# A two-block language model layer on one core: probability-weighted values multiplied once a head and once a head pair, exponentials ahead of slab highs, a running sum in four parts, four pool slabs split on VectorE

## The chip, the core and the metric

The kernel runs on one core of one Trainium2 chip. The number that counts is the device time of one launch in microseconds (us); the times of several launches are given with their median. The trace comes from one further launch under the hardware profiler. Its time is the span of the trace, from the first to the last instruction, and a little around it.

## The reference, cut to what matters

The input is 512 tokens of width 1024 in float32. The first block is a mixing layer (attention with two softmaxes beside a gated recurrence) and a layer of 16,384 experts; the second has a pooling mixer, a short convolution, latent attention with 16 heads, a second pooling mixer and a norm. The diff touches these parts:

```python
# first block, diff_attention: 4 heads, each with two score maps p; 16 meta tokens, then 4 blocks of 128 queries
    def block(q_blk, k_blk, v_blk, q_start):
        nq, nk = q_blk.shape[-2], k_blk.shape[-2]
        mask = jnp.arange(nk)[None, :] <= (q_start + jnp.arange(nq))[:, None]
        s = jnp.einsum('pbhqd,pbhkd->pbhqk', q_blk, k_blk).astype(jnp.float32)
        p = jax.nn.softmax(jnp.where(mask, s, neg), axis=-1)
        w = p[0] - lam * p[1]
        return jnp.einsum('bhqk,bhkv->bhqv', w.astype(v_blk.dtype), v_blk)

# first block, gla_chunk (the gated recurrence, 4 heads): the running sum of the log gates
    cum = jnp.cumsum(g, axis=2)

# first block, peer_ffn: the output of the experts (v_table has 16,384 rows of 1024)
    return jnp.einsum('nk,nkd->nd', hid.astype(xb.dtype), v_table[experts])

# second block, pool_mixer: the first product of the layer that follows the experts
    u, z = jnp.split(xn @ w_in, 2, axis=-1)

# second block, causal_block_attention (latent attention): 16 heads, 4 blocks of 128 queries
    def one_block(args):
        qn_b, qr_b, start = args
        s = (jnp.einsum('bqhd,bkhd->bhqk', qn_b, k_nope).astype(jnp.float32)
             + jnp.einsum('bqhr,bkr->bhqk', qr_b, k_rope).astype(jnp.float32)) * ATTN_SCALE
        q_idx = start + jnp.arange(Q_BLOCK, dtype=jnp.int32)
        mask = key_idx[None, :] <= q_idx[:, None]
        s = jnp.where(mask[None, None], s, jnp.float32(-1e30))
        p = jax.nn.softmax(s, axis=-1).astype(v.dtype)
        return jnp.einsum('bhqk,bkhd->bqhd', p, v)
```

All products are float32. The latent attention's output, times silu of a gate z, goes through the output projection `w_out`.

## The kernel before, in words

Activations stay on the chip, transposed: features on the 128 partitions, tokens on the free axis, as (feature tile, token). Weights come from memory as slabs of 128 x 1024 through a ring of four buffers, `slot`. A product with weights is done in float32 accuracy as three products of rounded halves (`product`, lines 307 to 311): each slab is cut into a high half, `whi`, which ScalarE copies (`slab_high`, L1755), and the rest, `wlo`, which either GpSimd subtracts (`split_slab`, L937) or VectorE (`slab_low`, L2349). Which of the two cuts a slab stands in a table made by `_low_counts` (line 101). Results leave the banks of the accumulator (`psA`, called `ring_banks` in the trace, and `psB`, called `work_banks`) by copies on ScalarE (`take`, L1912). The attention's own products (scores, transposes, values) are plain float32 products, and each of them shows as two records in the trace, except those on the bf16 mask.

Nothing reorders instructions. Each engine has its own hand-written list, and semaphores tie the lists together; so an instruction that waits holds all those behind it on its engine. SyncE's queue issues the slab transfers, ScalarE's queue a few small ones.

**Mixing.** There are 16 steps n = 4 h + i, for head h and query block i. TensorE's list in a step is: a `filler` (a tile of the projections `rq`, `ri` or `rg`, 24 products, by the table `FILL`), then `weigh(n - 1)` (L1293 for the key blocks, L1294 for the meta keys, 2 (i + 2) records), which adds the values times the turned weights of the step before; in steps 5 to 11 one `level` of the recurrence (L1308, 32 records); `turn(n)` (L1283, L1284), which transposes the weights of step n; and `scores(n + 1)` (L1254, mask L1258). Beside it, VectorE takes the maxima (L2614, L2616); ScalarE the exponentials (`exps`, L1952); VectorE the reciprocal sums, the scaling by lambda and the difference of the two maps, `wgt` (L2623 to L2631). `turn` waits for `wgt`. ScalarE copies the turned weights into `wT` (L1987, L1988), and after the fourth block of a head the finished values out of the accumulator (`take_attention`, L1973). The values of a query block may be weighed only when these copies are done, and `wT` has one buffer, so the copy of step n waits for `weigh(n - 1)`. In steps 5 to 11 VectorE also makes the keys of a level (`lev`: a difference, L2657 and L2658, then a product, L2665 and L2666), with an exponential by ScalarE between. Ahead of that stands the running sum `cum`, one scan over all four heads (L2638, 128 x 2112), after the weights of step 0. At the start ScalarE's list is: logarithm of the gates, high half of `rq` slab 0, copies of the values `av`, high halves of `rq` slabs 1 and 2, the exponentials of step 0, the high half of `rq` slab 3. GpSimd subtracts the low halves of the four `rq` slabs in that order, then clears a buffer (L968).

**End of the experts.** The 128 key tiles run in 32 groups of four. For each group VectorE makes the low halves of four tiles of expert values (`v_low`, L2973), and TensorE multiplies them (L309 to L311). After the last group VectorE adds two partial sums (`y_sum`). GpSimd, whose list has come free, cuts slabs 0 to 6 of `pin0`, the first weights of the pooling layer.

**Latent attention.** Eight pairs of heads, four query blocks each, make 32 steps s = 4 p + n. TensorE's list in step s: `scores(s + 1)` for both heads (L1615 on the 128 latent features, L1618 on the 64 rotated ones, mask L1620), in blocks 0 and 1 a head tile of a later pair, `turn(s)` (L1631), another head tile (a value tile in blocks 2 and 3), from step 26 on products of the output projection, and last `mla_weigh(s)` (L1644, 4 (n + 1) records of 128 columns), which multiplies the values with the turned probabilities `mpT`. VectorE takes the maxima (L3192) and their negatives (L3194), ScalarE the exponentials (L2278, with the row sums), VectorE the reciprocals (L3199) and the scaling (L3202), ScalarE copies the turned probabilities (`copy_turned`, L2286), in blocks 2 and 3 ahead of the next step's exponentials. The accumulator holds the scores of one step only, so `scores(s + 1)` waits for the exponentials of step s. At the end of a pair VectorE multiplies the result with the gate (`mla_gate`, L3207) and cuts it in halves (`mla_split`, L3212, L3214). Ahead of the pairs, ScalarE copies the eight rotated query tiles (`qrope`), issues the transfers that swap their halves (`swap_halves`, L1780, four after tile 3 and four after tile 7), and makes the high halves of the first head slabs between them.

The two weighings that the diff rewrites, before:

```python
                for kb in range(i + 1):
                    pe.matmul(o, av[:, kb, h * P:(h + 1) * P], wT[:, kb, :], start=(kb == 0), stop=False)
                pe.matmul(o, av[:, TT, h * P:(h + 1) * P], wT[:, TT, :], start=False, stop=True).then_inc(a_o, 1)
...
                    for kb in range(n + 1):
                        mm = pe.matmul(psA[:, 2 + e, n * P:(n + 1) * P], vh[p // 2 % 2][:, kb, (2 * p + e) % 4, :],
                                       mpT[:, e, kb, :], start=(kb == 0), stop=(kb == n))
```

## Time and profile before

| what | value |
|---|---|
| median of three launches | 3090.19 us (3089.02 to 3092.47) |
| the profiled launch | 3093.18 us, span 3091.4 us |
| mean granted clock of TensorE | 0.996 of full speed |
| TensorE products (PE) | 3044.5 us busy, 98%, 15,919 records |
| VectorE (DVE) | 2047.7 us, 66% |
| ScalarE (ACT) | 1169.7 us, 38% |
| GpSimd (POOL) | 747.7 us, 24% |
| DMA | 541.28 MB, mean 175 GB/s |

In the rows, L12 is line 12 of the kernel, `out<-in` names the tiles written and read, and "x3" counts instructions that stand together. A figure in square brackets is the time for which the engine sat idle before that row, and behind the arrow stands what ended the idle time. PE is TensorE; ACTq and SPq are the DMA issues on the queues of ScalarE and SyncE. The columns of a timeline are start, time from the start of the first to the end of the last instruction of the row, engine, line, operation, tiles, shapes and count, in us. Products are pipelined, so their records overlap. TensorE's granted clock (PEclk) is 1.0 at 2.4 GHz and 0.5 at 1.2 GHz.

### The profile page before, as it was taken

To read this page: it belongs to the slowest core of one execution; us is meant where nothing else is said; L and a number is where in the kernel's file an instruction comes from. 1 tells how busy PE (TensorE), PEld (TensorE's weight loads), DVE (VectorE), ACT (ScalarE), POOL (GpSimd) and SP (SyncE) were. 2 spreads that over 40 slices of the span, in tenths; PEclk is the share of its full clock that TensorE was granted. 3 is DMA by queue.
4 is the path that set the end of the run, shared out by engine and by line. 5 is a ranking of instruction groups with operands and counts; after the bars stand their busy time and mean duration, and the time that the engine had idled before them with its cause. 6 is when DMAs were issued, how large, how long until landed. Compare 5 with 4: busy or idle time off the path is not lost.

```text
span 3091.4 us, 42447 instructions
## 1 busy us (share of the span) xinstructions
PE 3044.5 (98%) x15919; PEld 2600.3 (84%) x15919; DVE 2047.7 (66%) x3454; ACT 1169.7 (38%) x1674; POOL 747.7 (24%) x419
## 2 busy tenths in 40 slices
PE   8999999999999999999999999999999999999998
PEld 7688889999999988888888888888887867788887
DVE  6685549998899679888866665444444354446663
ACT  4354344354555433333333223333324344323322
POOL 2302434433333334444320002000003421240000
PEclk9999999999999999999999999999999999999999
DMA  5301336589999999999913323333322321123222
GB/s 163 91 28 42 102 134 204 170 274 350 344 356 356 351 386 391 390 376 386 367 60 95 95 89 102 95 97 99 96 95 92 102 72 35 48 96 95 95 89 96
DMA packets 182859, 541.28 MB, mean 175 GB/s; under 512 B 17728, under 2 KB 59968, under 8 KB 181824
## 3 DMA queue, kind: packets, MB, share of 16 engines
q1 hardware_dynamic: 127040, 376.58, 35.8%
q0 software_dynamic: 36864, 134.23, 11.5%
q10 hardware_dynamic: 18816, 28.62, 2.8%
q8 instruction: 86, 1.41, 0.2%
q14 instruction: 53, 0.43, 0.0%
HBM read 481.92 MB, written 52.69 MB: 173 GB/s over the span
## 4 chain that ended last, share of the span: by engine, by line
PE 87%; DVE 6%; DMA 3%; ACT 2%; issue 1%; SPq 0%; POOL 0%; ACTq 0%; DVEq 0%
PE ring_banks L309 24%; PE ring_banks L311 24%; PE ring_banks L310 24%; PE work_banks L309 2%; PE work_banks L310 2%; PE work_banks L311 2%; PE work_banks L1471 2%; PE ring_banks L1644 1%; PE work_banks L1615 1%; DMA v<-v 1%; DMA u_row<-u_rows,row_numbers 1%; DMA slot<-w 1%; DVE vlo L2973 1%; PE ring_banks L1308 1%; PE work_banks L1618 1%
## 5 line engine op out<-in xcount | busy, mean ns | idle before, releaser
L309 PE MATMUL ring_banks<-xx,wlo 128*128 128x512 f32 (+2 forms) x2704 | 1000.1, 370 | 3.9 <-DVE wlo L2349 1.6
L311 PE MATMUL ring_banks<-xx,whi 128*128 128x512 f32 (+2 forms) x2704 | 991.1, 367 | 0.0
L310 PE MATMUL ring_banks<-xx,whi 128*128 128x512 f32 (+2 forms) x2256 | 819.6, 363 | 0.0
L1755 ACT ACTIVATE whi<-slot 128x1024 fp32r<-128x1024 f32 x427 | 451.7, 1060 | 901.0 <-DMA slot<-w 575.5
L937 POOL TENSOR_TENSOR wlo<-slot,whi 128x1024 fp32r<-128x1024 f32 x155 | 381.5, 2469 | 1402.5 <-ACT whi L1755 1372.3
L309 PEld LDWEIGHTS ring_banks<-xx,wlo 128*128 128x128 f32 x2704 | 509.2, 188 | 68.5 <-DVE wlo L2349 1.8
L311 PEld LDWEIGHTS ring_banks<-xx,whi 128*128 128x128 f32 x2704 | 509.0, 188 | 63.6
L310 PEld LDWEIGHTS ring_banks<-xx,whi 128*128 128x128 f32 x2256 | 424.8, 188 | 47.1 <-issue 0.2
L2349 DVE TENSOR_TENSOR wlo<-slot,whi 128x1024 fp32r<-128x1024 f32 x272 | 331.9, 1223 | 176.7 <-ACT whi L1755 166.5
L2137 ACT ACTIVATE vhi<-v 128x1024 fp32r<-128x1024 f32 x128 | 135.6, 1062 | 312.2 <-DMA v<-v 310.7
L959 POOL DMA_INDIRECT v_row<-v,row_numbers x128 | 190.8, 1491 | 239.6 <-DVE row_sum L2924 196.9
L950 POOL DMA_INDIRECT u_row<-u_rows,row_numbers x128 | 168.2, 1314 | 303.9 <-DVE u_row L2831 278.4
L309 PE MATMUL ring_banks<-vhi,glo 128*128 128x512 f32 x512 | 200.2, 391 | 4.4 <-DVE vlo L2973 3.8
L310 PE MATMUL ring_banks<-vlo,ghi 128*128 128x512 f32 x512 | 199.9, 390 | 0.0
L311 PE MATMUL ring_banks<-vhi,ghi 128*128 128x512 f32 x512 | 199.7, 390 | 0.0
L2831 DVE SCALAR_TENSOR_TENSOR u_row<-u_row,token_rows 128x1024 f32<-128x1024 f32 x128 | 153.8, 1237 | 11.3 <-DMA u_row<-u_rows,row_numbers 11.2
L2924 DVE SCALAR_TENSOR_TENSOR row_sum<-v_row,row_weights,row_sum 128x1024 f32<-128x1024 f32 x126 | 154.9, 1279 | 0.0
L2973 DVE TENSOR_TENSOR vlo<-v,vhi 128x1024 fp32r<-128x1024 f32 x128 | 154.6, 1270 | 0.0
L309 PEld LDWEIGHTS ring_banks<-vhi,glo 128*128 128x128 f32 x512 | 96.4, 188 | 26.0 <-issue 5.9
L311 PEld LDWEIGHTS ring_banks<-vhi,ghi 128*128 128x128 f32 x512 | 96.5, 189 | 20.2
L310 PEld LDWEIGHTS ring_banks<-vlo,ghi 128*128 128x128 f32 x512 | 96.5, 189 | 19.9
L2557 DVE TENSOR_TENSOR hT<-hT,ring_banks 128x512 f32<-128x512 f32 x32 | 22.0, 686 | 132.8 <-PE ring_banks L311 132.7
(515 smaller groups left out, 4759.4 us busy)
## 6 DMA issues: line engine op xcount, KB each, us to landing
slot<-w SPq DMA_DIRECT2D x301, 512.0 KB, 3.6
slot<-u SPq DMA_DIRECT2D x128, 512.0 KB, 5.1
v<-v SPq DMA_DIRECT2D x128, 512.0 KB, 8.5
gates<-stage SPq DMA_DIRECT2D x47, 512.0 KB, 9.3
early<-early ACTq DMA_DIRECT2D x120, 192.0 KB, 5.2
gbuf<-gates SPq DMA_DIRECT2D x30, 768.0 KB, 9.3
ge<-early SPq DMA_DIRECT2D x30, 768.0 KB, 12.2
hT<-xT SPq DMA_DIRECT2D x8, 256.0 KB, 6.7
```

Source lines behind the costliest of these rows:

```text
L309: pe.matmul(out, w[1], x[0], start=start, stop=False)
L310: pe.matmul(out, w[0], x[1], start=False, stop=False)
L311: return pe.matmul(out, w[0], x[0], start=False, stop=stop)
L937: pool.tensor_tensor(w_lo, slot[s % RING], w_hi.bitcast(F32), ALU.subtract).then_inc(split, 1)
L950: pool.indirect_dma_start(u_row[s % U_RING], None, a["u_rows"], bass.IndirectOffsetOnAxis(ap=row_at[:, s:s + 1], axis=0)).then_inc(r_l[s % ...
L959: pool.indirect_dma_start(v_row[s % V_RING], None, a["v"].rearrange("g p (r d) -> (g p r) d", r=4), bass.IndirectOffsetOnAxis(ap=row_at[:, ...
L1755: act.activation(whi[s % RING], slot[s % RING], ACT.Copy).then_inc(whr, 1)
L2137: act.activation(vhi[b][:, r, :], vbuf[b][:, r, :], ACT.Copy).then_inc(p_vh, 1)
L2349: dve.tensor_tensor(w_lo, slot[s % RING], w_hi.bitcast(F32), ALU.subtract).then_inc(split_v_, 1)
L2831: dve.scalar_tensor_tensor(row, row, 1.0, xt, ALU.mult, ALU.mult, accum_out=row_hid[:, s:s + 1]).then_inc(r_use, 1)
L2924: dve.scalar_tensor_tensor(total, row, row_w[:, s:s + 1], total, ALU.mult, ALU.add).then_inc(r_use, 1)
L2973: dve.tensor_tensor(vlo[b][:, r, :], vbuf[b][:, r, :], vhi[b][:, r, :].bitcast(F32), ALU.subtract).then_inc(p_vs, 1)
```

## The change

The values of a head are multiplied with the weights once, after the head's fourth query block, and those of a pair of latent heads once, after the pair's fourth block. One product per key block then covers all later query blocks: 512, 384, 256 and 128 columns, and in the mixing 512 for the meta keys. The turned weights of a head stay in a buffer of their own (`weightsT`, `metaT`; `mpT` grows), laid over other tiles, and the semaphores count heads and pairs in place of steps. ScalarE copies the turned probabilities of a pair in two instructions in place of one. The high half of `rq` slab 0 moves ahead of the logarithm, those of slabs 1 and 2 behind the exponentials of step 0. The running sum is four scans, one a head, behind the maxima of steps 1 to 4. Slabs 0 to 3 of `pin0` are cut by VectorE at the end of the experts, and the addition of the two partial sums moves to the start of the last group. Ahead of the latent heads the copy of a query tile and the issue of the swaps change places with the high halves of two head slabs. A small table (`rcnt`) is moved to another place.

```diff
--- before.py
+++ after.py
@@ -108,6 +108,7 @@
...
             by_vector = (who and not (name in ("pin0", "cin", "pin1") and slab < start + 7) or
+                         name == "pin0" and slab < start + RING or
                          name == "ri" and slab == start + 3 or
@@ -242,6 +243,7 @@
...
 FIRST_LEVEL = 5
+KEY_STEP = 400
 G_COPIES = 2 * GLA_LEVELS + HEADS
@@ -444,7 +446,8 @@
...
         wgt = region("wgt", TM)
-        wT = region("wT", TT + 1, P)
+        metaT = region("metaT", T)
+        weightsT = [over(f"weightsT{h}", place["gate" if h < HEADS - 1 else "kT"], TT * KEY_STEP + TT * P) for h in range(HEADS)]
         tiny = region("tiny", 4, 2)
...
@@ -759,6 +763,23 @@
...
+        def probs_turned(e, queries, keys):
+
+            if e == 0:
+                return mpT[:, queries, keys, :]
+            if isinstance(queries, slice):
+                return mpT[:, keys, queries.start + 1:queries.stop + 1, :]
+            return mpT[:, keys, queries + 1, :]
+
+        def turned_keys(h, kb):
+
+            k0 = kb * (KEY_STEP + P)
+            return weightsT[h][:, k0:k0 + (TT - kb) * P]
+
+        def turned_queries(h, i):
+
+            return weightsT[h][:, i * P:i * P + (i + 1) * KEY_STEP].rearrange("p (k c) -> p k c", c=KEY_STEP)[:, :, 0:P]
+
         def pick(parts, *index):
@@ -989,9 +1010,10 @@
...
                 fetch_v(s)
-            for name in ("pin0", "cin"):
-                for x in range(7):
-                    split_slab(SLAB_AT[name] + x)
+            for x in range(RING, 7):
+                split_slab(SLAB_AT["pin0"] + x)
+            for x in range(7):
+                split_slab(SLAB_AT["cin"] + x)
             split_slabs(SLAB_AT["mlat"], SLAB_AT["pin1"] - SLAB_AT["mlat"])
@@ -1283,15 +1305,13 @@
...
-            def weigh(n):
-                h, i = divmod(n, TT)
-                pe.wait_ge(a_c, n + 1)
-                if i == 0 and h:
+            def weigh(h):
+                pe.wait_ge(a_c, TT * (h + 1))
+                if h:
                     pe.wait_ge(a_oc, h)
-                o = psA[:, 3, i * P:(i + 1) * P]
-                for kb in range(i + 1):
-                    pe.matmul(o, av[:, kb, h * P:(h + 1) * P], wT[:, kb, :], start=(kb == 0), stop=False)
-                pe.matmul(o, av[:, TT, h * P:(h + 1) * P], wT[:, TT, :], start=False, stop=True).then_inc(a_o, 1)
+                for kb in range(TT):
+                    pe.matmul(psA[:, 3, kb * P:T], av[:, kb, h * P:(h + 1) * P], turned_keys(h, kb), start=(kb == 0), stop=False)
+                pe.matmul(psA[:, 3, :], av[:, TT, h * P:(h + 1) * P], metaT, start=False, stop=True).then_inc(a_o, 1)
@@ -1328,8 +1348,8 @@
...
                     filler(*part)
-                if n:
-                    weigh(n - 1)
+                if n and n % TT == 0:
+                    weigh(n // TT - 1)
                 if 0 <= lv < GLA_LEVELS:
@@ -1351,7 +1371,7 @@
...
-            weigh(HEADS * TT - 1)
+            weigh(HEADS - 1)
             filler("rg", 3, 0, 8)
@@ -1631,19 +1651,19 @@
...
-            def mla_weigh(s):
-
-                p, n = divmod(s, TT)
-                if n == 0 and p:
+            def mla_weigh(p):
+
+                if p:
                     pe.wait_ge(m_z, p)
-                if n == 0 and p % 2 == 0:
+                if p % 2 == 0:
                     pe.wait_ge(out_, TILE_AT["mhead"] + HEAD_TILE_N["v", 2 * p + TT - 1] + 1)
-                pe.wait_ge(m_c, s + 1)
+                pe.wait_ge(m_c, TT * (p + 1))
                 for e in range(2):
-                    for kb in range(n + 1):
-                        mm = pe.matmul(psA[:, 2 + e, n * P:(n + 1) * P], vh[p // 2 % 2][:, kb, (2 * p + e) % 4, :],
-                                       mpT[:, e, kb, :], start=(kb == 0), stop=(kb == n))
-                    if s == STEPS - 1 and e == 0:
+                    for kb in range(TT):
+                        mm = pe.matmul(psA[:, 2 + e, kb * P:T].rearrange("p (a b) -> p a b", b=P),
+                                       vh[p // 2 % 2][:, kb, (2 * p + e) % 4, :], probs_turned(e, slice(kb, TT), kb),
+                                       start=(kb == 0), stop=(kb == TT - 1))
+                    if p == PAIRS - 1 and e == 0:
                         mm.then_inc(m_v0, 1)
@@ -1692,7 +1712,8 @@
...
                     out_product(x)
-                mla_weigh(s)
+                if n == TT - 1:
+                    mla_weigh(p)
             for x in range(OUT_AT_STEP[STEPS - 1].stop, len(OUT_ORDER)):
@@ -1930,17 +1951,14 @@
...
             take_values(0)
+            slab_high(SLAB_AT["rq"])
             act.wait_ge(s_f, 1)
             act.activation(cum, cum, ACT.Ln).then_inc(s_g, 1)
-            slab_high(SLAB_AT["rq"])
             for t in range(1, TT):
...
             act.activation(av[0:M, TT, :], psB[0:M, 3, :], ACT.Copy).then_inc(out_, 1)
-            for r in (1, 2):
-                slab_high(SLAB_AT["rq"] + r)
-
@@ -1968,12 +1986,13 @@
...
-            def take_attention(n):
-                act.wait_ge(a_o, n + 1)
-                act.activation(mixed[:, n // TT, :], psA[:, 3, :], ACT.Copy).then_inc(a_oc, 1)
+            def take_attention(h):
+                act.wait_ge(a_o, h + 1)
+                act.activation(mixed[:, h, :], psA[:, 3, :], ACT.Copy).then_inc(a_oc, 1)
             exps(0)
-            slab_high(SLAB_AT["rq"] + 3)
+            for r in (1, 2, 3):
+                slab_high(SLAB_AT["rq"] + r)
             for n in range(HEADS * TT):
@@ -1982,10 +2001,10 @@
...
                 act.wait_ge(a_t, n + 1)
-                if n:
-                    act.wait_ge(a_o, n)
-                act.activation(wT[:, 0:i + 1, :], psB[:, 3, 0:(i + 1) * P].rearrange("p (a b) -> p a b", b=P), ACT.Copy)
-                act.activation(wT[:, TT, :], meta_turned(i), ACT.Copy).then_inc(a_c, 1)
+                if i == 0 and h:
+                    act.wait_ge(a_o, h)
+                act.activation(turned_queries(h, i), psB[:, 3, 0:(i + 1) * P].rearrange("p (a b) -> p a b", b=P), ACT.Copy)
+                act.activation(metaT[:, i * P:(i + 1) * P], meta_turned(i), ACT.Copy).then_inc(a_c, 1)
                 if n == FIRST_LEVEL + GLA_LEVELS + 1:
@@ -1997,9 +2016,9 @@
...
                 if n == HEADS * TT - 1:
-                    take_attention(n)
+                    take_attention(h)
                 elif n and i == 0:
-                    take_attention(n - 1)
+                    take_attention(h - 1)
                 if n in FILLED:
@@ -2253,18 +2272,19 @@
...
                 take(qrope[:, t, :], TILE_AT["mqr"] + t)
+                if t in (4, 7):
+                    slab_high(head0 + t // 3)
                 if t % 4 == 3:
...
                     swap_halves(rope_halves[:, t - 3:t + 1, :], qrope[:, t - 3:t + 1, :], s_swap[t // 4])
-                if t in (4, 6):
-                    slab_high(head0 + t // 2 - 1)
             slab_high(head0 + 3)
...
                     act.wait_ge(s_rope, 2 * HEADS + 9)
-                    act.wait_ge(m_v, max(8 * (i // TT - 1), 1))
+                if x == "v" and i >= 2 * TT:
+                    act.wait_ge(m_v, 2 * (i // TT - 1))
                 dst = (qh[:, i % 4, :] if x == "q" else kh[:, i % 4, :] if x == "k" else
@@ -2279,12 +2299,14 @@
...
             def copy_turned(s):
-                n = s % TT
+                p, n = divmod(s, TT)
                 act.wait_ge(m_t, s + 1)
-                if s:
-                    act.wait_ge(m_v, s)
-                act.activation(mpT[:, :, 0:n + 1, :], psB[:, 2:4, 0:(n + 1) * P].rearrange("p e (a b) -> p e a b", b=P),
-                               ACT.Copy).then_inc(m_c, 1)
+                if n == 0 and p:
+                    act.wait_ge(m_v, p)
+                for e in range(2):
+                    mm = act.activation(probs_turned(e, n, slice(0, n + 1)),
+                                        psB[:, 2 + e, 0:(n + 1) * P].rearrange("p (a b) -> p a b", b=P), ACT.Copy)
+                mm.then_inc(m_c, 1)
@@ -2631,11 +2653,12 @@
...
-            def sums():
-                dve.wait_ge(s_g, 1)
-                dve.wait_ge(s_tab3, 32)
-                cflat = cum.rearrange("p h t -> p (h t)")
-                dve.tensor_tensor_scan(cflat, reset, cflat, 0.0, ALU.mult, ALU.add).then_inc(g_cs, 1)
+            def sums(h):
+                if h == 0:
+                    dve.wait_ge(s_g, 1)
+                    dve.wait_ge(s_tab3, 32)
+                dve.tensor_tensor_scan(cum[:, h, :], reset[:, h * TM:(h + 1) * TM], cum[:, h, :], 0.0,
+                                       ALU.mult, ALU.add).then_inc(g_cs, 1)
@@ -2689,12 +2712,10 @@
...
                 weights(n)
-                if n == 0:
-                    sums()
                 if n == FILLED_FIRST["ri"]:
...
                 if lv == -1:
-                    dve.wait_ge(g_cs, 1)
+                    dve.wait_ge(g_cs, HEADS)
                 if lv == 0:
@@ -2712,6 +2733,8 @@
...
                     maxima(n + 1)
+                if n < HEADS:
+                    sums(n)
                 if lv == -1:
@@ -2988,6 +3011,9 @@
...
             for g in range(GROUPS):
+                if g == GROUPS - 1:
+                    dve.wait_ge(r_use, 2 * SLOTS)
+                    dve.tensor_tensor(y_sum[0], y_sum[0], y_sum[1], ALU.add).then_inc(r_use, 1)
                 if g > 1:
@@ -3003,8 +3029,8 @@
...
                     use(s)
-            dve.wait_ge(r_use, 2 * SLOTS)
-            dve.tensor_tensor(y_sum[0], y_sum[0], y_sum[1], ALU.add).then_inc(r_use, 1)
+            for r in range(RING):
+                slab_low(SLAB_AT["pin0"] + r)
             dve.wait_ge(r_kept, 32)
@@ -3203,7 +3229,7 @@
...
             def mla_gate(p):
-                dve.wait_ge(m_v, TT * (p + 1))
+                dve.wait_ge(m_v, p + 1)
                 dve.tensor_tensor(mz[:, 2 * p:2 * p + 2, :], psA[:, 2:4, :], mz[:, 2 * p:2 * p + 2, :], ALU.mult).then_inc(m_z, 1)
...
```

## Rows read from the trace of the kernel before

**Rows 1.** The page, the chain that ended last: shares of the span by engine.
```profile
PE 87%; DVE 6%; DMA 3%; ACT 2%; issue 1%; SPq 0%; POOL 0%; ACTq 0%; DVEq 0%
```

**Rows 2.** Waits of TensorE: what it waited for, us in total, times, longest.
```profile
PE work_banks L1283 <- DVE wgt L2631: 4.0, 1, 4.0
PE ring_banks L309 <- DVE vlo L2973: 3.8, 3, 2.7
PE ring_banks L309 <- ACT qrope L1912: 2.9, 1, 2.9
PE ring_banks L1644 <- ACT mpT L2286: 1.6, 1, 1.6
```

**Rows 3.** Windows: us, busy PE, PEld, DVE, ACT, POOL, then PEclk, DMA share, GB/s.
```profile
124.00:131.00 7.00, 6.16 (x18) 4.26 (x19) 6.00 (x5) 1.34 (x6) 0.29 (x1) 0.51 0.00 0
1561.00:1565.00 4.00, 4.00 (x11) 3.18 (x12) 3.12 (x1) 0.00 (x0) 2.04 (x1) 0.57 0.00 0
```

**Rows 4.** Timeline of 113 to 136 us, VectorE, GpSimd, ScalarE and one turn.
```profile
120.29 4.09 DVE L2627 TENSOR_SCALAR probs<-probs,tiny 128x144 f32<-128x144 f32 x1
...
124.70 4.55 DVE L2638 TENSOR_TENSOR_SCAN cum<-reset,cum 128x2112 f32<-128x2112 f32 x1
...
115.47 7.08 POOL L937 TENSOR_TENSOR wlo<-slot,whi 128x1024 fp32r<-128x1024 f32 x3 [0.49 <-ACT whi L1755]
...
122.50 1.79 POOL L968 MEMSET raw<- 128x2048 f32 x1
...
116.36 1.28 ACT L1952 ACT_TABLE_LOAD   x1
...
134.69 0.38 PE L1283 MATMUL work_banks<-const,wgt 128*128 128x128 f32 x2
```

**Rows 5.** Chain of waits, 158 to 232 us: start, us, what; a level of mixing.
```profile
173.62 1.14 DVE lev L2666
...
174.81 3.79 PE ring_banks L1308 x32
```

**Rows 6.** Timeline of TensorE at step 8 of the mixing, 187 to 200 us.
```profile
192.35 1.05 PE L1293 MATMUL ring_banks<-wT,av 128*128 128x128 f32 x8
...
194.19 3.79 PE L1308 MATMUL ring_banks<-lev 128*128 128x64 f32 x32 [0.56 <-DVE lev L2666]
```

**Rows 7.** Timeline of 1549 to 1570 us, GpSimd and VectorE.
```profile
1549.97 13.07 POOL L937 TENSOR_TENSOR wlo<-slot,whi 128x1024 fp32r<-128x1024 f32 x4 [21.57 <-ACT whi L1755]
...
1554.10 6.71 DVE L2973 TENSOR_TENSOR vlo<-v,vhi 128x1024 fp32r<-128x1024 f32 x2
```

**Rows 8.** Line L2973 by shape: ns minimum, median, maximum; first and last start.
```profile
L2973 DVE TENSOR_TENSOR vlo<-v,vhi x128: 1209/1219/3432, 1033.5 to 1557.4; 128x1024 fp32r<-128x1024 f32 x128
```

**Rows 9.** Timeline of 2474 to 2488 us, ScalarE and its DMA queue.
```profile
2479.74 1.06 ACT L1755 ACTIVATE whi<-slot 128x1024 fp32r<-128x1024 f32 x1 [2.70 <-DMA slot<-w]
...
2481.31 3.01 ACTq L1780 DMA_DIRECT2D rope_swapped<-qrope  x4
...
2485.33 0.58 ACT L1912 ACTIVATE qh<-ring_banks 128x512 f32<-128x512 f32 x1
```

**Rows 10.** Timeline of 2560 to 2592 us, a latent pair from its last block on.
```profile
2564.67 0.82 PE L1631 MATMUL work_banks<-const,mp 128*128 128x128 f32 x6
...
2566.72 1.50 PE L1644 MATMUL ring_banks<-mpT,vh 128*128 128x128 f32 x12
...
2567.58 0.20 ACT L2278 ACTIVATION_READ_ACCUMULATOR mp<-work_banks,mneg 128x1 f32 x1
...
2568.02 0.88 DVE L3202 TENSOR_SCALAR mp<-mp,mrec 128x512 f32<-128x512 f32 x2
2568.06 0.61 PE L1615 MATMUL work_banks<-kh,qh 128*128 128x128 f32 x4
...
2571.42 1.95 PE L1644 MATMUL ring_banks<-mpT,vh 128*128 128x128 f32 x16
...
2573.20 1.03 PE L1615 MATMUL work_banks<-kh,qh 128*128 128x256 f32 x4
```

More of the change, by code:

```diff
@@ L537, in build @@
         win = [region(f"window{x}", TM) for x in range(2)]
-        rcnt = region("rcnt", 4, M)
         pfew = region("pfew", M)
         ptmp = region("ptmp", T)
+        top[0] = COLUMNS - 9 * P // 2
+        rcnt = region("rcnt", 4, M)
         top[0] = stay
@@ L564, in build @@
         rope_halves, key_halves = over("rope_swapped", place["xn"], 8, T), over("rope_key_swapped", place["mp0"], T)
-        mpT = region("mpT", 2, TT, P)
+        mpT = region("mpT", TT, TT + 1, P)
         mmax = region("mmax", 2, 2)
@@ L3232, in _ @@
             for e in range(2):
-                dve.wait_ge(m_v0 if e == 0 else m_v, 1 if e == 0 else STEPS)
+                dve.wait_ge(m_v0 if e == 0 else m_v, 1 if e == 0 else PAIRS)
                 z = mz[:, MLA_HEADS - 2 + e, :]
```

## The prediction, on record before the changed kernel ran

> **What bounds the kernel now.** I read the page first, then who TensorE waited for, then the granted clock by stretches, then the timeline of every engine at each place that the diff touches. The page's chain of waits lies on TensorE for 87% of the span [rows 1], so an edit counts only where it changes TensorE's instructions, its waits or its clock. TensorE's list of waits is short [rows 2]; four of its lines lie where the diff works: 4.0 us on the attention weights, 2.7 us on a low half of the expert values, 2.9 us on a ScalarE copy before the latent heads, 1.6 us on the copy of turned probabilities. Two are followed by the lower of the two clock levels (1.2 instead of 2.4 GHz): the mean granted clock is 0.51 in 124 to 131 us and 0.57 in 1561 to 1565 us [rows 3]. A stretch at half clock costs half its length while TensorE has work.
>
> **Part 1, the order ahead of the first weights.** Before, the weights of step 0 reach TensorE late because one VectorE operation, normally 0.3 us, takes 4.09 us: it runs beside three GpSimd splits (7.08 us, 2.36 each) and a memset (1.79), and ends with the memset [rows 4]. In the new order the splits of `rq` slabs 1 to 3 start only after the exponentials of step 0. ScalarE's work up to the copy of the meta values is the same in sum (end 114.4 us), but the high half of `rq` slab 0 (1.05 us) is now first, so its low half is there at about 111.8 and TensorE's first filler starts at 114.5 instead of 115.1. Table load 1.28 us [rows 4] and two exponentials (0.75) end at 116.5; VectorE needs 1.15 for the weights, its scalar operation is over at 117.3, and GpSimd's next split starts at 117.5: the cover is 0.2 us. The filler (24 matmuls of 0.2285) ends at 120.0, the weights are there at 117.7: the 4.0 us wait goes, and the half clock behind it. TensorE reaches its turn of step 1 at 120.0 + 0.25 turn + 0.9 scores + 5.5 filler = 126.65 instead of 134.69 [rows 4], 8.0 us earlier, 0.44 of it because the weighing of step 0 is no longer ahead of it (that is counted in part 2).
> What is late next: the three splits and the memset now run without a gap from 117.5 to 126.4, and the maximum, the first quarter of the sum and the weights of step 1 fall into them. Quartering the sum (4.55 us before [rows 4], 1.14 each) puts each quarter under the wait for the next exponentials, which costs nothing if VectorE isn't held. If no operation is held, the weights are there in time (0); if each waits for the end of GpSimd's queue and the slab behind it, they come at 129.6 (2.9 late). Both ends for the range; I take 1.0, as one of the two held operations before got in at a boundary between splits and one didn't. Part 1: -8.0 + 0.4 + 1.0 = -6.6.
> The Trainium skill (SBUF — State Buffer, Who interferes with whom) says that a VectorE instruction with two SBUF inputs waits for a GpSimd one that reads SBUF, and that the one issued first keeps the shared ports to its end. By that rule each quarter of the sum can be held by a whole split; no row here shows a scan beside a split. Its result is rival C.
>
> **Part 2, mixing once a head.** 112 matmul records of 128 columns become 40 of 128 to 512 columns, with the same columns in sum. What changes is where they stand. Until now the weighing of the step before lay between filler and turn; it now comes after each fourth step in one piece of 3.0 us. Where TensorE is the later one, that is neutral; where VectorE is, the removed piece leaves a hole and the work is paid again later. In steps 6 to 11 the level matmuls start the moment VectorE's decayed keys are done [rows 5]: nothing is saved there. In step 8 the five matmuls from 192.35 become the whole head, so the level starts at 195.4 instead of 194.2 [rows 6]: +1.2, less 0.44 saved in step 5. Head 2 is weighed in step 12 with no filler: 3.0 instead of 1.4, +1.6. Head 3: 1.1 us of three pieces is saved before ScalarE's fixed chain to the last copies, 1.9 added behind it: +0.8. Head 0 is TensorE-bound, only the split of `ri` slab 3, now later by a quarter sum, gives back 0.4. Part 2: 0.4 + 0.8 + 1.6 + 0.8 = +3.6. Below, zero if all holes get filled; above, 5.
>
> **Part 3, pool slabs on VectorE.** The four GpSimd splits of `pin0` (13.07 us for 4) run against VectorE's last four low halves, two of which take 6.71 us [rows 7] where the median of one is 1.22 [rows 8]; TensorE waits 2.7 for them [rows 2], then runs at half clock for 3.4 us [rows 3]. With the splits behind those halves in VectorE's own queue, these end at 1549.7 + 4 x 1.24 = 1554.7, before TensorE is free (1558.2). The moved addition (1.24 us) fits VectorE's idle 3.4 us at 1544; the four splits (5 us) end at 1560, their first reader comes at 1583, and the next work in VectorE's queue at 1574. Part 3: -2.7 - 1.7 = -4.4; zero if the halves stay late.
>
> **Part 4, entry to the latent heads.** The wait of 2.9 us is for the last query copy, which stood behind a slab that ScalarE had to wait for [rows 2, 9]. It moves ahead of that slab, so TensorE starts at 2479.1 instead of 2481.3. But the first head's copy is still behind the slab's arrival, the four DMA issues on ScalarE's queue (3.0 us) and the next slab: 2479.74 + 1.06 + 3.01 + 1.05 = 2484.9 instead of 2485.33 [rows 9]. TensorE's third head tile waits for it, so the hole moves from before the first tile to before the third (2482.6 to 2485.5). I count 0: -1.1 if the clock stays up, +0.6 if it falls behind the new hole as it fell behind the old one. Behind it, the weighing of step 1 no longer waits for its copy (1.6 us [rows 2]); scores that wait for the exponentials take most of that: -0.7.
>
> **Part 5, latent values once a pair.** In pairs 0 to 5 the scores of step 3 end at 2564.67 (the turn starts). TensorE then has the turn and a value tile (to 2566.72) and the weighing of 12 records (1.34 us, to 2568.06) before the next scores [rows 10]. Those must wait for step 3's exponentials, which end at 2567.58 + 0.20 = 2567.78. With the weighing gone, TensorE is there at 2566.72 and waits; the copy ahead of these exponentials, now two instructions, adds 0.1. So of 1.34 us only 0.1 is saved, and the 1.34 are paid again at the end of the pair: +1.23 a pair, 7.4 for six. VectorE's scaled probabilities (2568.90 [rows 10]) hold the next turn just as long, so it can't be won back there. The split copy in step 3 delays the weighing by 0.1: 0.6. Pair 6 has output products in the hole: 0. Pair 7 loses most of the pieces of its steps 1 and 2 in the same way, +1.8. Sum +9.8; lower end 4 (half of each hole), upper end 11.
> **The matmuls themselves.** 320 records in the latent part become 128, and 112 in the mixing 40. Four records of 128 columns take 0.61 us, of 256 columns 1.03 [rows 10]: 0.82 ns a column, and at most 0.05 us fixed a record. By the old weighing (1.34 / 12 = 0.1117 a record of 128) the fixed part is 0.0065. New: 40,960 columns x 0.82 + 128 x 0.0065 = 34.4 against 35.7; mixing 12.0 against 12.5. -1.8; ends -2.9 and +5.
>
> **Sum.** -6.6 + 3.6 - 4.4 - 0.7 + 0 + 9.8 - 1.8 = -0.1 us. The profiled execution took 3093.18 us (span 3091.4 and 1.8 around it), 3.0 above the median of the runs, 3090.19; applied to the median: 3090.1 us.
>
> **Rivals.** A measurement of this kernel can tell about 0.2%, 6.2 us, from no change.
> A, the forecast, 3090.1, by itself 3086 to 3095: chance 0.45.
> B, the holes close: the latent holes of part 5 and those of part 2 cost little, because TensorE gets there later than the rows say (wider matmuls, more switching), and the gains of parts 1 and 3 stay. For it: the margins are about a microsecond in thousands of instructions. Against it: the scores' wait for the exponentials stands in the code, and both its ends in [rows 10]. Without 70% of the 13.4 us: 3080.7. Chance 0.19.
> C, GpSimd keeps VectorE in step 1: 2.9 us late instead of 1.0, and the clock falls behind that hole for 3.0: +4.9, 3095.0. For it: the 4.09 us row. Against: ScalarE's wait for the slab behind leaves gaps in GpSimd's queue. Chance 0.16.
> D, on the slower side: the clock falls behind the holes of the latent pairs. A hole of 1.2 us would be followed by 3.4 us at half clock: +1.7 in each of six pairs, 3100.3. It decides from the length of hole at which the clock falls: the 2.7 and 4.0 us waits are followed by the half clock, the 1.6 us wait on the turned copy isn't [rows 2, 3]. Chance 0.13.
> E, the change doesn't do what it says in part 3 (the low halves stay late for another reason, as ScalarE's four slab highs in the same stretch): +4.4, 3094.5. Chance 0.07.
>
> **How the numbers follow.** Faster by over 0.2% (under 3084.0) are most of B (0.16) and 0.03 of A: 0.19. Slower (over 3096.4) are D, 0.03 of C and 0.02 of A: 0.18. The rest, 0.63, is within 0.2%. The range reaches into B and D until 0.2 is left out: 3082 to 3099.
>
> **What would show it.** Part 1: no TensorE wait for `wgt` near 120 us and clock 1.0 in 115 to 140; a wait of about 1 us at the turn of step 1. Part 2: the first level matmuls of step 8 start a microsecond later after their scores than before. Part 3: no `vlo` wait at the last group, clock 1.0 behind it, GpSimd idle there. Part 4: TensorE's wait on `qrope` under 1 us and a new one on `qh` of 2 to 3 us. Part 5: a TensorE wait of 1.1 to 1.3 us before the one-block scores (`work_banks<-kh,qh`, 128 columns) of six pairs, and 24.6 us a pair becoming 25.9. The prediction is wrong if those pair waits are missing, if the clock falls in the latent pairs, or if the wide weighing of a pair takes less than 4.1 or more than 5 us.

## The result, and the profile after

The changed kernel takes 3098.69 us in the median of 7 launches (3097.30 to 3103.08); the kernel before takes 3090.19 us. The ratio is 1.0031, with a 95% interval of 1.0022 to 1.0041: 8.5 us slower, where 3090.1 us and no change were forecast. The profiled launch took 3100.46 us with a span of 3098.7 us.

First, what ended last and what TensorE waited for. The page's chain by engine, after:

```profile
PE 91%; DVE 4%; DMA 2%; ACT 2%; issue 1%; ACTq 0%; SPq 0%; POOL 0%; DVEq 0%
```

TensorE's waits after (line waited for: us in total, times, longest):

```profile
PE work_banks L1635 <- ACT mp L2298: 8.1, 8, 1.1
PE ring_banks L1328 <- DVE lev L2689: 3.6, 5, 1.1
PE work_banks L1305 <- DVE wgt L2653: 3.3, 1, 3.3
...
PE ring_banks L311 <- ACT qh L1933: 2.5, 1, 2.5
...
PE ring_banks L1313 <- ACT metaT L2007: 1.6, 2, 1.4
...
PE ring_banks L311 <- ACT qrope L1933: 0.7, 1, 0.7
```

Against [rows 2], the wait on `vlo` and the one on `mpT` are gone. The wait on `wgt` is still there, 3.3 us instead of 4.0, and now belongs to step 1. The 2.9 us on `qrope` have become 0.7 and 2.5 on `qh`. The eight waits for the exponentials of the latent pairs are new: six of 1.04 or 1.05 us before one-block scores (those of the second to the seventh pair), and 1.09 and 0.68 us before the four-block scores of the first and the last pair. In the mixing the waits for the levels have grown to 3.6 us, and a weighing now waits 1.4 us for its copies at the last head. The levels' waits before:

```profile
PE ring_banks L1308 <- DVE lev L2666: 0.7, 2, 0.6
```

The clock, by windows of the changed kernel (columns as in [rows 3]):

```profile
114.00:140.00 26.00, 22.69 (x104) 16.71 (x103) 14.37 (x19) 10.63 (x24) 14.96 (x6) 0.93 0.25 77
128.40:131.80 3.40, 3.40 (x10) 1.98 (x11) 1.41 (x3) 0.76 (x3) 0.00 (x0) 0.50 0.00 0
172.80:179.60 6.80, 6.80 (x28) 5.14 (x28) 3.00 (x4) 2.57 (x3) 0.00 (x0) 0.50 0.00 1
```

The half clock that stood behind the 4.0 us wait before (0.51 in [rows 3]) stands behind the 3.3 us wait now (0.50 from 128.4 us), and there is a second stretch in the mixing, at 172.8 us.

### The profile page after: what moved, and what is told of

Read it like the earlier page. It is cut to its first block, busy times and chain, and to the rows that moved or that the text cites. A ratio compares the mean times of both kernels' runs of the same rounds, so it can differ in the third digit from the quotient of the medians.

```text
span 3098.7 us, 41918 instructions
## 1 busy us (share of the span) xinstructions
PE 3044.5 (98%) x15655; PEld 2580.4 (83%) x15655; DVE 2042.3 (66%) x3461; ACT 1170.5 (38%) x1706; POOL 735.7 (24%) x415
## 4 chain that ended last, share of the span: by engine, by line
PE 91%; DVE 4%; DMA 2%; ACT 2%; issue 1%; ACTq 0%; SPq 0%; POOL 0%; DVEq 0%
PE ring_banks L311 25%; PE ring_banks L313 25%; PE ring_banks L312 25%; PE work_banks L311 2%; PE work_banks L312 2%; PE work_banks L313 2%; PE work_banks L1491 2%; PE ring_banks L1663 1%; PE work_banks L1635 1%; DMA slot<-u 1%; PE ring_banks L1328 1%; PE work_banks L1638 1%; PE work_banks L1651 1%; DMA slot<-w 1%; PE work_banks L1276 0%
## 5 line engine op out<-in xcount | busy, mean ns | idle before, releaser
L958 POOL TENSOR_TENSOR wlo<-slot,whi 128x1024 fp32r<-128x1024 f32 x151 | 369.8, 2456 | 1415.8 <-ACT whi L1776 1385.5
L2996 DVE TENSOR_TENSOR vlo<-v,vhi 128x1024 fp32r<-128x1024 f32 x128 | 147.9, 1216 | 0.0
```

The source lines that it names most:

```text
L958: pool.tensor_tensor(w_lo, slot[s % RING], w_hi.bitcast(F32), ALU.subtract).then_inc(split, 1)
L2996: dve.tensor_tensor(vlo[b][:, r, :], vbuf[b][:, r, :], vhi[b][:, r, :].bitcast(F32), ALU.subtract).then_inc(p_vs, 1)
```

## The experiments

Each run is timed beside the kernel before on its chip (3089.9 to 3090.2 us in the median). Times of one kernel mostly scatter by 3 to 4 us either way from launch to launch, so a difference of one or two microseconds is read from the traces, not from the times: the same stretch, between the same two instructions of TensorE, is compared in several traces.

**One part at a time.** The parts don't depend on each other, so four runs hold one part each, with the hunks of the change that belong to it.

Part 1, ScalarE's order and the sum in four:

```diff
             exps(0)
-            slab_high(SLAB_AT["rq"] + 3)
+            for r in (1, 2, 3):
+                slab_high(SLAB_AT["rq"] + r)
...
-                if n == 0:
-                    sums()
...
+                if n < HEADS:
+                    sums(n)
```

> The kernel before with part 1 alone (order ahead of the first weights, the running sum in four). Theory H (GpSimd's splits hold VectorE for as long as they stand in a row): TensorE waits about 3 us for the weights of step 1 in place of 4.0 us for those of step 0, the clock falls behind that wait for 3.4 us or more, and TensorE is only 2 to 3 us earlier at 137 us than in the kernel before: about 3087.5 us. Theory P (part 1 as predicted, the rest of the miss lies elsewhere): a wait of 1.0 us, no half clock, 6.6 us earlier: about 3083.6 us.

Measured: 3089.34 us, ratio 0.9996 (0.9986 to 1.0005). The wait for the weights of step 1 is 2.9 us, as in Theory H, and the median is nearer to H's. Its half clock is not there: in the profiled launch (3085.41 us, one of the quickest of the ten) the clock stayed up behind the wait. The first scores of the mixing, the turn of step 1, and the window behind it:

```profile
110.44 0.52 PE L1254 MATMUL work_banks<-kT,qT 64*128 64x144 f32 x4
...
127.53 0.44 PE L1283 MATMUL work_banks<-const,wgt 128*128 128x128 f32 x2 [2.88 <-DVE wgt L2629]
```

```profile
127.60:133.00 5.40, 5.40 (x27) 3.97 (x28) 3.48 (x7) 2.76 (x7) 0.28 (x1) 1.00 0.00 0
```

Part 2, mixing once a head:

```diff
-                if n:
-                    weigh(n - 1)
+                if n and n % TT == 0:
+                    weigh(n // TT - 1)
```

> The kernel before with part 2 alone (mixing values once a head). Theory H (holes and the clock behind them): the level products of steps 6 and 7 wait 0.5 to 1.1 us for VectorE, the clock falls to half in that stretch for 3.4 to 6.8 us, and with 1.2 us at step 8, 1.9 at step 12 and 2.5 at the last head the kernel is 6 to 9 us slower: 3096 to 3099 us. Theory P (prediction: +3.6 for the moved pieces, -0.5 for wider products, full clock from 140 to 280 us): 3093.3 us. Theory W (the wide products on strided columns are slow in themselves): one head's weighing takes over 4 us in place of 3.0 us, and no new wait shows.

Measured: 3094.75 us, ratio 1.0018 (1.0008 to 1.0028), between H and P. The levels wait 4.0 us in five places, but no half clock stands at 173 to 180 us. TensorE's list, turn of step 1 and last head, and the end of the last weighing before the change:

```profile
131.41 0.38 PE L1295 MATMUL work_banks<-const,wgt 128*128 128x128 f32 x2
...
257.56 2.42 PE L1303 MATMUL ring_banks<-weightsT,av 128*128 128x512 f32 x8 [1.40 <-ACT metaT L1998]
259.82 1.02 PE L1304 MATMUL ring_banks<-metaT,av 128*128 128x512 f32 x2
```

```profile
259.36 0.39 PE L1294 MATMUL ring_banks<-wT,av 128*128 128x128 f32 x2
```

The turn of step 1 is 3.3 us earlier than in [rows 4]; the last weighing ends at 260.84 us (259.82 + 1.02), where it ended at 259.75. From one to the other the mixing became 4.4 us longer, less 0.44 saved ahead of the turn: 3.9, where the forecast has 3.1 (3.6 less 0.5 for the wider products). One head takes 3.3 us (257.56 to 260.84), so the wide products aren't slow, and W falls.

Part 3, pool slabs:

```diff
+                         name == "pin0" and slab < start + RING or
...
+            for r in range(RING):
+                slab_low(SLAB_AT["pin0"] + r)
```

> The kernel before with part 3 alone (four pool slabs and the addition on VectorE). Prediction's part 3: the 2.7 us wait on vlo and the half clock behind it go, -4.4 us: 3085.8 us. Rival E (the low halves stay late for another reason): 3090.2 us and a wait on vlo of over 2 us.

Measured: 3087.19 us, ratio 0.9989 (0.9980 to 0.9999). The 2.7 us wait on `vlo` at the last group and the half clock behind it are gone. Rival E falls. From the first low half of the expert values to the first copy of a rotated query tile it takes 1426.6 to 1429.2 us in the six profiled launches with part 3 and 1430.5 to 1433.3 in the six without, 4.4 us less in the mean.

Part 5, latent values once a pair:

```diff
-                mla_weigh(s)
+                if n == TT - 1:
+                    mla_weigh(p)
```

> The kernel before with part 5 alone (latent values once a pair, two copies). Theory H (the next pair's scores wait for the exponentials whether the weighing fills that time or not): a wait of about 1.05 us in each of seven or eight pairs, a pair 1.24 us longer, full clock, +8 to +9 us: 3098.7 us. Theory W (wide products slow in themselves): the weighing of a pair takes more than 5 us and the waits don't account for the loss. If the loss of the whole change lay in the mixing only: 3090 us.

Measured: 3098.88 us, ratio 1.0028 (1.0018 to 1.0037): as much as the whole change loses, from this part by itself. From the first one-block scores to the product on `token_factor` behind the output projection TensorE takes 290.6 us in the profiled launch before, and 299.3 us both here and in the changed kernel: 8.7 us more. The waits are the same to the digit:

```profile
PE work_banks L1624 <- ACT mp L2289: 8.1, 8, 1.1
```

**Part 1 without GpSimd beside it.** VectorE makes the three low halves itself, while it has nothing to do:

```diff
+                         name == "rq" and slab > start or
                          name == "ri" and slab == start + 3 or
...
                 weights(n)
+                if n == 0:
+                    for r in (1, 2, 3):
+                        slab_low(SLAB_AT["rq"] + r)
```

> Part 1 alone, with the low halves of rq slabs 1 to 3 made by VectorE (in the 3.7 us that it waits for the scores of step 1) in place of GpSimd, so that nothing of GpSimd's stands beside the weights of step 1. Theory H (the predicted 6.6 us were lost because GpSimd's row of splits held three VectorE operations): no wait for the weights of step 1, no half clock behind it, 6 to 7.5 us faster than before: 3083 to 3084.5 us. Rival K (the loss has another cause, as the clock falling wherever the order changes, or the sum in four): still within 2 us of the kernel before, 3088 to 3090 us.

Measured: 3084.79 us, ratio 0.9982 (0.9972 to 0.9991). There is no wait and no half clock. From the first scores of the mixing to the turn of step 1, the weights of step 1 with VectorE and GpSimd, first in the changed kernel:

```profile
110.73 0.52 PE L1276 MATMUL work_banks<-kT,qT 64*128 64x144 f32 x4
...
115.26 8.12 POOL L958 TENSOR_TENSOR wlo<-slot,whi 128x1024 fp32r<-128x1024 f32 x3 [5.88 <-ACT whi L1776]
...
119.94 1.25 DVE L2660 TENSOR_TENSOR_SCAN cum<-reset,cum 128x528 f32<-128x528 f32 x1
...
121.34 2.06 DVE L2647 TENSOR_TENSOR tiny<-tiny,lamc 128x1 f32<-128x1 f32 x1
123.32 1.81 POOL L989 MEMSET raw<- 128x2048 f32 x1
123.43 1.85 DVE L2649 TENSOR_SCALAR probs<-probs,tiny 128x272 f32<-128x272 f32 x1
125.09 2.38 POOL L958 TENSOR_TENSOR wlo<-slot,whi 128x1024 fp32r<-128x1024 f32 x1
125.32 2.45 DVE L2653 SCALAR_TENSOR_TENSOR wgt<-probs,tiny 128x272 f32<-128x272 f32 x1
127.83 0.44 PE L1305 MATMUL work_banks<-const,wgt 128*128 128x128 f32 x2 [3.31 <-DVE wgt L2653]
```

and in this run, with its window of 114 to 140 us in the second fence:

```profile
110.55 0.52 PE L1255 MATMUL work_banks<-kT,qT 64*128 64x144 f32 x4
...
115.10 3.49 DVE L2348 TENSOR_TENSOR wlo<-slot,whi 128x1024 fp32r<-128x1024 f32 x3
...
121.12 0.16 DVE L2624 TENSOR_TENSOR tiny<-tiny,lamc 128x1 f32<-128x1 f32 x1
121.32 0.36 DVE L2626 TENSOR_SCALAR probs<-probs,tiny 128x272 f32<-128x272 f32 x1
121.72 0.50 DVE L2630 SCALAR_TENSOR_TENSOR wgt<-probs,tiny 128x272 f32<-128x272 f32 x1
122.51 2.39 POOL L938 TENSOR_TENSOR wlo<-slot,whi 128x1024 fp32r<-128x1024 f32 x1 [11.56 <-ACT whi L1756]
...
124.63 0.38 PE L1284 MATMUL work_banks<-const,wgt 128*128 128x128 f32 x2
```

```profile
114.00:140.00 26.00, 26.00 (x131) 20.45 (x130) 15.48 (x28) 12.98 (x28) 6.40 (x3) 1.00 0.25 76
```

Three operations that take 0.16, 0.36 and 0.50 us by themselves took 2.06, 1.85 and 2.45 us. Each began while a GpSimd operation ran and ended 0.01 to 0.3 us behind its end: the third split (123.38), the memset (125.13), the next split (127.47). In the run without them (GpSimd's memset, with no split ahead of it, runs at 109 us) TensorE is busy for 26.00 of 26.00 us. From the first scores to the turn of step 1 it takes 21.6 us in the profiled launch before the change (134.69 in [rows 4]), and 21.3 and 21.4 in parts 3 and 5 alone:

```profile
113.07 0.52 PE L1254 MATMUL work_banks<-kT,qT 64*128 64x144 f32 x4
```

It takes 17.1 us in the changed kernel, in part 1 alone and in the run with the pair in two below, and 14.1 here and in the three versions at the end, which have the same splits. So GpSimd's row costs 3.0 us there.

**Filling the place in the latent pair.** The changed kernel, weighing blocks 0 to 2 in the third step and block 3 in the fourth:

```diff
-                if n == TT - 1:
-                    mla_weigh(p)
+                if n >= TT - 2:
+                    mla_weigh(p, n == TT - 1)
```

> The changed kernel, with the latent values weighed in two pieces a pair: blocks 0 to 2 at the end of the third step (the place where TensorE waits 1.05 us for the exponentials), block 3 at the end of the fourth. The products stay wide (384 to 128 columns). Theory H (the 8.7 us of part 5 are the emptied place and nothing else): the waits before the one-block scores go, a pair is 1.2 us shorter, 3089 to 3091 us. Theory W (wide products or the two copies cost it): 3096 to 3099 us.

Measured: 3091.90 us, ratio to the kernel before 1.0010 (1.0000 to 1.0019); 6.8 us below the changed kernel. TensorE in one pair, first of the changed kernel, then of this run:

```profile
2566.77 0.68 PE L1635 MATMUL work_banks<-kh,qh 128*128 128x128 f32 x4 [1.04 <-ACT mp L2298]
...
2570.24 4.55 PE L1663 MATMUL ring_banks<-mpT,vh 128*128 128x512 f32 x16
2574.63 1.03 PE L1635 MATMUL work_banks<-kh,qh 128*128 128x256 f32 x4
...
2592.64 0.68 PE L1635 MATMUL work_banks<-kh,qh 128*128 128x128 f32 x4 [1.05 <-ACT mp L2298]
```

```profile
2560.48 2.76 PE L1665 MATMUL ring_banks<-mpT,vh 128*128 128x384 f32 x12
2563.08 0.61 PE L1635 MATMUL work_banks<-kh,qh 128*128 128x128 f32 x4
...
2566.44 2.00 PE L1665 MATMUL ring_banks<-mpT,vh 128*128 128x128 f32 x16
2568.27 1.03 PE L1635 MATMUL work_banks<-kh,qh 128*128 128x256 f32 x4
...
2587.69 0.61 PE L1635 MATMUL work_banks<-kh,qh 128*128 128x128 f32 x4
```

The same scores before the change, one pair behind those of [rows 10]:

```profile
2592.70 0.61 PE L1615 MATMUL work_banks<-kh,qh 128*128 128x128 f32 x4
```

A pair is 25.87 us (2592.64 - 2566.77) in the first and 24.61 in the second, as before the change (24.64). The whole stretch of 290.6 us before and 299.3 in the changed kernel takes 290.8 here. The weighing of a pair takes 4.39 us in one piece (2574.63 - 2570.24) and 4.43 in two, where 40 records of 0.1117 us made 4.47: the wide products give 0.1 us a pair, no more. Two waits remain (1.8 us), both before four-block scores: 1.1 us in the first pair, where TensorE waited 1.6 us for `mpT` before the change, and 0.7 in the last.

**Filling the mixing in the same way:** blocks 0 to 2 in the head's last step, block 3 in the next one.

```diff
-                if n and n % TT == 0:
-                    weigh(n // TT - 1)
+                if n % TT == TT - 1:
+                    weigh(n // TT, False)
+                if n and n % TT == 0:
+                    weigh(n // TT - 1, True)
```

> Part 2 alone, with each head weighed in two pieces: blocks 0 to 2 in the head's last step, block 3 in the next head's first step where the kernel before has it. Theory H (the loss of part 2 is the wide piece after the head's end, where TensorE sets the pace or waited for the last copy): of 4.6 us some 3 come back at steps 8, 12 and at the last head, while the level waits of steps 6 and 10 stay: 3091 to 3093 us. Theory W (wide products on strided columns): no better than part 2 alone, 3094.8 us.

Measured: 3093.48 us, ratio 1.0011 (1.0001 to 1.0021). That is 1.3 us below part 2 alone, with intervals that overlap: by the times it is inconclusive. The waits of the levels fell from 4.0 to 2.0 us and the last head's from 1.4 to 0.2. The trace can't settle it, as the profiled launch has a mean clock of 0.57 from 210.8 to 222.8 us.

**What is worth keeping.** Three versions: parts 1 (VectorE's splits), 3, 4 and the pair in two; parts 1 and 3 alone; those two with part 4.

> The kernel before with part 1 as in the run with VectorE's splits, part 3, part 4 and the latent values in two pieces a pair; mixing once a step as before. Theory H: the gains add up, -6.5 (order) - 3.0 (pool slabs) - 1 (wider latent products): 3079.5 us, 3077 to 3083. If the gains don't add (the clock falls elsewhere instead, or TensorE only arrives earlier at a later wait): 3084 us or more.

> The kernel before with part 1 (low halves of rq slabs 1 to 3 on VectorE) and part 3, and nothing else: mixing and latent values weighed once a step. Theory H (only the parts that take a wait of TensorE away are worth something; the two pieces a pair give nothing for their wider products and lose 2 us at the last pair, as their trace shows): 3090 - 5.2 - 3.0 = 3082 us, or up to 2 us under the 3081.4 us of the version with two pieces: 3079 to 3082. Rival: the wider latent products carried part of that version's gain: 3083 us or more.

> The run with parts 1 (VectorE's splits) and 3, and part 4 (order at the entry of the latent heads) added. Prediction's part 4: no change by the order itself (the 2.9 us wait moves from the first head tile to the third), -0.7 with the weighing once a pair, which this one does not have: within 1 us of the run without it. Rival: the copy ahead of the slab is worth the 2.2 us that the first tile starts earlier: 2 us faster.

Measured: 3081.41 us (ratio 0.9969, 0.9956 to 0.9981), 3081.70 us (0.9972, 0.9961 to 0.9982) and 3079.45 us (0.9967, 0.9955 to 0.9979). The last is the quickest kernel found, 10.5 us below the kernel before and 19 below the changed one. The pair in two is not needed for it. The last two differ by part 4 and by 2.3 us, with intervals that overlap, and the traces don't show a gain from it: from the first copy of a rotated query tile to the first latent scores it takes 23.1 to 24.3 us in the eight profiled launches without part 4 and 23.2 to 24.5 in the four with it.

The stretch at half clock at 172.8 us was a question of its own. The run with the pair in two has the same mixing as the changed kernel; the first of these three has the mixing of before. Their windows:

```profile
172.80:179.60 6.80, 6.20 (x37) 4.61 (x36) 5.55 (x7) 4.34 (x8) 0.00 (x0) 1.00 0.00 1
```

```profile
188.40:195.20 6.80, 6.80 (x26) 5.18 (x26) 4.65 (x7) 3.85 (x8) 0.00 (x0) 0.51 0.00 1
```

The same mixing ran at full clock there (part 2 alone did too), and the mixing without the new waits had a stretch of half clock of its own. These are single launches: that the waits of the levels bring the clock down is not shown, and what does stays open. In the profiled launch of the changed kernel the stretch is worth 2.6 us: from the turn of step 2 to the end of the last weighing it takes 125.0 us, and 122.3 to 122.5 in the run with the pair in two and in part 2 alone.

## Why the prediction was wrong, step by step

| step | forecast, us | measured alone, us | by stages of the traces, us |
|---|---|---|---|
| part 1, order ahead of the first weights | -6.6 | -0.9 | -4.3; half clock behind the wait, in two of three launches, +1.6 |
| part 2 with its products | +3.1 | +4.6 | +3.9 |
| part 3, pool slabs | -4.4 | -3.0 | -4.4 |
| part 4, entry | 0 and -0.7 | not alone; -2.3 beside parts 1 and 3 | none seen |
| part 5 with its products | +8.5 | +8.7 | +8.7 |
| sum | -0.1 | +9.4 without part 4; the whole +8.5 | +3.9 at full clock |

The column measured alone is the difference of medians, each with about 3 us either way. The last column compares the stretches named above. The 1.6 us are read from the turn of step 1 to that of step 2, which takes 8.6 us where half clock follows the wait (the changed kernel and the pair in two) and 7.0 in part 2 alone. With them and the 2.6 us at 172.8 us the stages come to 8.1 us, near the 8.5 between the medians; how often other launches have these two stretches is not known.

- **The step that failed is in part 1:** "I take 1.0, as one of the two held operations before got in at a boundary between splits and one didn't". The term was taken too small: the weights of step 1 came 3.0 us late (17.1 - 14.1), and in the changed kernel the clock fell behind them. What got in at a boundary was the first quarter of the sum, which the weights don't need. It began at 119.94 us, as the second split ended (115.26 + 4.74 = 120.0). The third split then took 3.4 us instead of 2.4, so that the row of GpSimd's work ended later, and three of the four operations that make the weights were held; the reciprocal between them (0.17 us) was not. This is rival C's mechanism, with its 2.9 us and its 3.0 for the clock, which I gave 0.16; it would have set the sum at +4.8. The run with VectorE's own splits shows the lateness as GpSimd's doing: with GpSimd away, the stretch is 7.4 us shorter than before the change, close to the forecast's 7.6 without the lateness, and the median 5.2 us lower. Of the 8.6 us between forecast and result the term is 2.3 by the stages (-4.3 instead of -6.6), 3.9 with the half clock behind it, and 5.7 by the medians.
- What stays open in part 1 is the rest of its median. The profiled launch of part 1 alone is 4.8 us under the kernel before, near its stages' 4.3, but the median is only 0.9 under. Half clock behind the wait, as in two other launches, would be 1.6 of that; what the other launches lost is not shown.
- The measured time is near rival D's 3100.3 us by accident: D's mechanism did not occur, the clock is 1.00 in 2490 to 2700 us.
- The rows that should have set the price stood in the trace of before, 30 us ahead of the stretch that I read. VectorE and GpSimd at 86 to 95 us:

```profile
86.66 8.47 POOL L937 TENSOR_TENSOR wlo<-slot,whi 128x1024 fp32r<-128x1024 f32 x3 [3.46 <-ACT whi L1755]
87.27 2.77 DVE L2597 TENSOR_TENSOR kT<-kT,ropt 128x528 f32<-128x528 f32 x1
90.07 2.80 DVE L2594 TENSOR_TENSOR ropt<-raw,cosA 128x528 f32<-128x528 f32 x1
92.80 2.90 DVE L2595 TENSOR_TENSOR kT<-kT,sinA 128x528 f32<-128x528 f32 x1
95.73 0.71 DVE L2597 TENSOR_TENSOR kT<-kT,ropt 128x528 f32<-128x528 f32 x1
```

  Three operations of 0.7 us in a row, each as long as a split (2.8 to 2.9 us here). This chain lost one split per link, not one in two. A link can lose more: the 4.09 us of [rows 4] are the rest of a split and the whole memset behind it.
- **Part 5 was right** in place and size: 1.04 us of wait at the one-block scores (a little under the forecast's 1.1 to 1.3), 25.87 us a pair (25.9 forecast), full clock in the pairs, so rivals B and D fall. Six one-block scores wait, and the one behind pair 6 doesn't, as forecast. The wider products gave 0.1 us a pair instead of 0.16.
- **Part 2 was right in its places**, and by its trace 0.8 us too small (3.9 instead of 3.1). The rest of the 4.6 us in the median is within the scatter.
- **Part 3** was right in mechanism and, by its stage, in size: in the changed kernel the last four low halves take 4.62 us instead of 11.2 (1549.6 to 1560.8), one behind the other with no GpSimd beside them:

```profile
1552.94 4.62 DVE L2996 TENSOR_TENSOR vlo<-v,vhi 128x1024 fp32r<-128x1024 f32 x4
```

- **Part 4** went as described: the hole moved from the first head tile to the third (2.5 us on `qh`), and in this launch the clock stayed up; in two of the other three launches with part 4 it fell there. Of the 0.7 us behind it little was found: the scores that wait for the exponentials in the first pair took 1.1 of the 1.6 us.
- The rows of before come from a launch 3.0 us above the median, with two waits of 1.7 us together for a ScalarE copy at 87 and 90 us, where nothing was edited and the other eleven profiles show 0 to 0.8. The prediction took the 3.0 us off in one sum; its parts don't carry them.

## What to carry to other kernels

A matmul that fills a wait is free where it stands, and costs nearly its whole length where it is gathered into one wide piece (1.23 of 1.34 us a pair here); look at what the instruction behind it waits for before you move it. When VectorE and GpSimd share a stretch, look in the trace for which VectorE operations of the chain were held beside GpSimd before, price each of those at one whole GpSimd operation or more, and give the splits to whichever engine would otherwise be idle ahead of the chain. Sort a list of edits by the wait that each one takes away: here two of five were worth 8 us (with one step given to another engine), and one cost 9.

## What the runs showed of the hardware

The Trainium skill (SBUF — State Buffer, Who interferes with whom) says that VectorE and GpSimd share a pair of ports as an exclusive lock, taken by whichever issues first. The trace agrees in both directions: a scan that came first (1.25 us, ahead by 20 ns at most) made a 2.4 us split into one of 3.4, in all three launches with this order, and a product of one column, 128x1, was held for 2.06 us instead of 0.16. The order of issue does not tell everything: in [rows 4] the scaling waits from 120.29 us, and the memset, which starts at 122.50, still runs ahead of it to its end. I had not expected so small an operation to pay for a whole split. Not every operation pays: beside a split the reciprocal took its usual 0.17 us and the maximum 0.72, as in the run without GpSimd there.

The length of a wait alone does not settle whether the clock falls behind it, as rival D took it to. The five waits of 4.0 us for the first weights and the two of 3.3 us were followed by half clock, and the one of 2.88 us was not. At the entry to the latent heads the clock fell behind waits of 2.0 us (mean 0.74 in the 6.6 us that follow, in the first of the three versions) and 2.4 us (the pair in two), and stayed at 1.00 behind 2.5 us (the changed kernel) and 2.6 us (the last version). What else decides it is not shown.
